# Expert rows gathered from the residual, the result written by plain scatter, and gathers moved behind the scatter on the GpSimd queue

## The chip, the cores and the metric

The kernel is one program on one core of a Trainium2 chip. The metric is device time in microseconds (us). Engines are named as in the profile: PE is TensorE, PEld its weight loads, DVE is VectorE, ACT is ScalarE, POOL is GpSimd, SP is SyncE, which only issues DMAs here.

## What is computed

One decoder layer, batch 1, 1024 tokens of width 1024, all in float32 precision:

```python
h = rms_norm(x, norm1_g)
# h @ w_in -> differential attention (4 heads) and chunked retention (4 heads), each projected
# to 1024 columns, merged by sigmoid gates, then one output projection:
x = x + merged @ w_out
h2 = rms_norm(x, norm2_g)
x = x + hier_moe(h2, ...)      # the part that the change is about

# hier_moe: top-1 of 4 groups, then top-2 of the 8 experts in that group
g_idx = argmax(h2 @ w_gr + b_gr);  p_g = softmax(...)[g_idx]
top_v, top_i = top_k(expert_logits_of_group, 2);  w = softmax(top_v) * p_g
# for each of a token's two experts e:
out += w * ((silu(h2 @ w_gate[e]) * (h2 @ w_up[e])) @ w_down[e])
```

There are 32 experts of inner width 512; 1024 tokens with two experts each make 2048 rows, 64 for an expert on average. `rms_norm(x, g)` is `x * rsqrt(mean(x*x) + eps) * g`.

## The kernel before, in words

Every engine has its own instruction stream, written out by hand, and waits on counting semaphores. Full precision is had by splitting each operand into a high part (ACT, `float32r` copy) and a low part (DVE, the difference), and by three matmuls for each product (`split3`, L105 to L107).

The stages, in order: (1) a prologue that norms the eight token tiles, turns them (`turn_tile`, PE L599) and splits them (`high_tile`, `low_tile`), interleaved with the first attention steps; each of steps 0 to 4 of head 0 begins with `turn_tile(s + 2)`; (2) four heads of attention and retention; (3) gates and branch projections; (4) the output projection in 16 half tiles (`out_proj`), with the residual added by DVE (`add_residual`, L1618) into the tile `x2`, and the router interleaved: sum of squares on ACT, `rstd2` on POOL, logits on PE, the choice of group and experts and the row tables on DVE; (5) the 32 experts.

In stage 4 POOL also multiplies `x2` by the gain of the second norm (`gain_half`, L1305), ACT scales the product by `rstd2` (L1152), and SP stores it as `h2_rows` in DRAM (`store_h2`) and `x2` itself as the start of the output (`store_x2`). `ids_rows` holds, for each of 128 places and each expert, the token id at that place, or an id out of bounds for an empty place; `w_rows` holds the routing weights in the same order. The 16 matmuls that sort the weights (L889) stand before the first expert on PE.

Stage 5 runs one expert a step, in the order of `expert_at`, which goes round the four groups; a token's two experts are in one group. A step `e` is:

- PE: 48 matmuls of gate and up (`run_gate_up(e)`), 8 transposes of the next expert's rows (`turn_x`, L562, `scores<-xe`), 24 matmuls of the last expert's down projection (`run_down(e - 1)`), 4 transposes of `hid` (L562, `turned<-hid`). PE runs in this order, and `turn_x` waits until the gather of expert `e + 1` has landed in `xe` (`xe_landed`).
- ACT: silu of the gate, `x_high` (`xeH`, one copy of 128x1024 out of PSUM, L1162), high parts of two weight pieces, `hid_high` (L1166), high parts of four weight pieces (L1158).
- DVE: `hidden` (L1768), low part of a weight piece (L1692), `x_low` (`xeL`, L1763), low of a piece, `rows_out(e - 1)` (`y` = result times weight, L1791), `hid_low` (L1772), low of four pieces.
- SP: 1 MB loads of six weight pieces an expert into ten slots; a load is issued when its slot has been used.
- POOL: `gather_rows(j + 3)` (L1324) as soon as `turn_x` has read the single `xe` tile (`xeT_done`), then `scatter_rows(j)` (L1332), which waits for `y` and adds the rows to the output in DRAM in the DMA itself (`compute_op=ALU.add`); a scatter waits for the scatter of the same group four experts earlier. `y` has two tiles.

In a step `e` of the loop over the experts POOL therefore gathers the rows of expert `e + 2`, then scatters those of expert `e - 1`.

Of the kernel before, what the change touches and what calls it, by code (L numbers as in the profile page):

```python
# [34 lines left out]
R_DIFFS, R_WEIGHTS = 90, 99  # L35
# [74 lines left out]
def decoder_layer(nc, T):  # L110
    with ExitStack() as ctx:
# [43 lines left out]
        posf = small[:, 40:48]  # L155
        posi = sb("posi", [P, 8], I32)
# [86 lines left out]
        h2 = sb("h2", [P, 2, 1024], F32, at=R_A + 4 * KIB)  # L243
        x2_sq = sb("x2_sq", [P, 512], F32, at=R_A + 12 * KIB)
        g2_row = sb("g2_row", [P, 1024], F32, at=R_A + 14 * KIB)
# [17 lines left out]
        rt = region(oTH_at, oTH_end - 8 * KIB)  # L263
        consts_late.append(rt("consts_late", [P, N_CONST - LATE]))
        cur_at = oTH_end - 8 * KIB
# [13 lines left out]
        wsel = rt("wsel", [P, 8, 2])  # L279
        cur_ids = rt("cur_ids", [P, 1], I32)  # L280
        cur_w = rt("cur_w", [P, 1])
        rdead = region(cur_at, oTH_end)
        logits = rdead("logits", [P, N_TILES, 36])
        count_masks = rdead("count_masks", [P, 256], F32R)
        oh = rdead("oh", [P, 8, 2, 32])
        mask = rdead("mask", [P, 8, 32], F32R)
        before = rdead("before", [P, 9, 32], F32R)
        pick_lo = rt("pick_lo", [P, 2, 2, 128], F32R)
        keyid1 = rt("keyid1", [P, 8, 2, 32], F32R)
        pick_hi = sb("pick_hi", [P, 6, 2, 128], F32R, at=R_A + 18 * KIB)  # L290
        cur = sb("cur", [P, 1024], F32, at=cur_at)

        def pick(t, c):
            return pick_lo[:, t, c, :] if t < 2 else pick_hi[:, t - 2, c, :]

        rs = region(R_WORK + 16 * KIB, R_WORK + 20 * KIB)
        ids_rows = rs("ids_rows", [P, 256], I32)
        w_rows = rs("w_rows", [P, 256])
        counts_f = rs("counts_f", [P, 33])
        counts_i = rs("counts_i", [P, 33], I32)  # L300
        gdiff = rs("gdiff", [P, 8, 4])
        gexp = rs("gexp", [P, 8, 4])
        gsum = rs("gsum", [P, 8])
        pgrp = rs("pgrp", [P, 8])
        vdiff = rs("vdiff", [P, 8])
        vexp = rs("vexp", [P, 8])
        vden = rs("vden", [P, 8])
# [9 lines left out]
        keyid = [ro(f"keyid{i}", [P, 256], F32R) for i in range(2)]  # L317
        key_w = [ro(f"key_w{i}", [P, 256]) for i in range(2)]
# [7 lines left out]
        xe = sb("xe", [P, 1024], F32, at=R_A)  # L326
# [6 lines left out]
        ys = [sb("y0", [P, 1024], F32, at=R_A + 20 * KIB), sb("y1", [P, 1024], F32, at=cur_at + 4 * KIB)]  # L333
# [6 lines left out]
        h2_dram = nc.dram_tensor("h2_rows", (1024, 1024), F32, kind="Internal").ap()  # L340
# [8 lines left out]
        h2_v = h2_dram.rearrange("(i p) d -> p i d", p=P)  # L349
# [10 lines left out]
        def x_bank(i, half):  # L360
# [12 lines left out]
            wD_landed0 wD_landed1 wD_high wD_low mH mL d_done x2_done g2_in router_in wrg_done n2_sq n2_rstd h2_gained h2_done x2T_done x2T_out lg_done logit_done h2_stored0 h2_stored1 masks_out  # L373
# [3 lines left out]
            hidH_done hidL_done y_out scattered0 scattered1 scattered2 scattered3 x2_stored cur_landed rows_weighed head_consts xe_zero v_w v_hi v_lo""".split()  # L377
# [55 lines left out]
        def _(sp):  # L433
# [46 lines left out]
            def load_router():  # L480
# [5 lines left out]
                             allow_slow_non_contiguous=True).then_inc(S["router_in"], DMA)  # L486

# [15 lines left out]
            sp.dma_start(g2_row[:], T["norm2_g"][0].partition_broadcast(P)).then_inc(S["g2_in"], DMA)  # L503
# [15 lines left out]
            def store_h2(i):  # L519
                sp.wait_ge(S["h2_done"], i + 1)  # L520
                sp.dma_start(h2_v[:, i, :], h2[:, i % 2, :]).then_inc(S[f"h2_stored{i % 2}"], DMA)

            def store_x2(i):
                sp.dma_start(out_v[:, i, :], x2[:, i, :]).then_inc(S["x2_stored"], DMA)

# [1322 lines left out]
```

## Time and profile before

| | us |
|---|---|
| median of 3 runs | 1512.54 (1512.49 to 1513.16) |
| the profiled execution, its own time | 1517.33 |
| its span, first to last instruction | 1515.4 |

| engine | busy us | share of the span |
|---|---|---|
| PE | 1438.9 | 95% |
| DVE | 1010.9 | 67% |
| ACT | 769.4 | 51% |
| POOL | 389.9 | 26% |

The experts take the last 612 us of the span, from about 903 us on. In a line of the timeline the columns are: start, duration, engine, source line, operation, output<-inputs, shapes, count, and in brackets the idle time before it and who ended it. Starts of consecutive instructions lie closer together than durations, since they overlap in the engine's pipeline; where the text adds up a sequence on one engine it goes by starts. A line of a stretch gives its bounds, its length, busy us and count of PE, PEld, DVE, ACT and POOL, then the granted TensorE clock (1.00 is 2.4 GHz, 0.50 is 1.2 GHz), the DMA engines' busy share and GB/s.

### The profile page before, as it was taken

How to read it: one execution, taken by the hardware profiler on the slowest of the kernel's cores; microseconds unless marked ns; L12 is line 12 of the kernel's file. 1: busy time of each engine (PE TensorE's matmuls, PEld its weight loads, DVE VectorE, ACT ScalarE, POOL GpSimd, SP SyncE). 2: the span in 40 equal slices, each digit the busy share in tenths (PEclk: the TensorE clock that was granted, in tenths of full speed). 3: DMA queues.
4: the chain of work that ended last, by engine and by line, in shares of the span. 5: the costliest groups of instructions: out<-in, count | busy, mean ns of one | idle time of the engine just before them, and what ended most of it. 6: DMA issues, size and time to landing. Idle time of an engine off the chain costs nothing.

```text
span 1515.4 us, 19199 instructions
## 1 busy us (share of the span) xinstructions
PE 1438.9 (95%) x7296; PEld 1206.0 (80%) x7297; DVE 1010.9 (67%) x1433; ACT 769.4 (51%) x1091; POOL 389.9 (26%) x448
## 2 busy tenths in 40 slices
PE   4899999999999999999999979999999999999995
PEld 4788888888888788888888867888888787887874
DVE  6764664664674533434332867999999898998884
ACT  5553453353453322323232436677777777767771
POOL 2224424424424300000001421333322121322411
PEclk9999999999999999999999979999999999999998
DMA  6110210210210233453341469999999999999981
GB/s 205 34 43 1 60 43 1 60 42 1 60 43 1 78 90 84 114 155 84 83 187 56 167 237 373 363 374 382 375 377 374 369 356 375 354 380 361 373 322 26
DMA packets 129996, 282.68 MB, mean 187 GB/s; under 512 B 15728, under 2 KB 94704, under 8 KB 105328
## 3 DMA queue, kind: packets, MB, share of 16 engines
q1 hardware_dynamic: 119216, 264.31, 47.9%
q0 software_dynamic: 9216, 16.81, 4.5%
q8 instruction: 60, 0.98, 0.3%
q10 hardware_dynamic: 1472, 0.32, 0.1%
q14 instruction: 32, 0.26, 0.1%
HBM read 273.00 MB, written 25.17 MB: 197 GB/s over the span
## 4 chain that ended last, share of the span: by engine, by line
PE 71%; DMA 12%; DVE 9%; issue 4%; POOL 2%; ACT 1%; SPq 0%; POOLq 0%; DVEq 0%; ACTq 0%
PE proj L105 14%; PE proj L107 14%; PE proj L106 13%; DMA w_slot<-in_w_up 11%; PE scores L105 5%; PE scores L107 5%; PE scores L106 5%; DVE w_low L1692 2%; PE outs L750 2%; PE scores L686 2%; PE turned L105 1%; PE turned L107 1%; PE turned L106 1%; DVE xeL L1763 1%; PE scores L562 1%
## 5 line engine op out<-in xcount | busy, mean ns | idle before, releaser
L1692 DVE TENSOR_TENSOR w_low<-w_slot,w_high 128x2048 fp32r<-128x2048 f32 x192 | 430.6, 2284 | 1.1 <-ACT w_high L1158 1.0
L1158 ACT ACTIVATE w_high<-w_slot 128x2048 fp32r<-128x2048 f32 x190 | 360.2, 1915 | 107.3 <-DMA w_slot<-in_w_up 42.9
L105 PE MATMUL proj<-w_high,xeH 128*128 128x512 f32 x512 | 206.6, 404 | 13.0 <-DVE xeL L1763 9.1
L107 PE MATMUL proj<-w_high,xeL 128*128 128x512 f32 x512 | 202.4, 395 | 0.0
L106 PE MATMUL proj<-w_low,xeH 128*128 128x512 f32 x512 | 202.2, 395 | 0.0
L1332 POOL DMA_INDIRECT out<-y,ids_rows x32 | 105.6, 3299 | 227.6 <-DVE y L1791 227.6
L105 PEld LDWEIGHTS proj<-w_high,xeH 128*128 128x128 f32 x512 | 97.8, 191 | 38.7 <-issue 11.3
L966 ACT ACTIVATE wCH<-wC_in 128x1024 fp32r<-128x1024 f32 x48 | 47.6, 1052 | 155.3 <-DMA wC_in<-in_w_branch_b 155.3
L1387 DVE TENSOR_TENSOR wCL<-wC_in,wCH 128x1024 fp32r<-128x1024 f32 x48 | 56.9, 1237 | 91.8 <-ACT wCH L966 91.8
L1324 POOL DMA_INDIRECT xe<-h_rows,ids_rows x32 | 58.3, 1823 | 230.8 <-PE scores L562 213.3
L107 PEld LDWEIGHTS proj<-w_high,xeL 128*128 128x128 f32 x512 | 97.8, 191 | 21.4
L106 PEld LDWEIGHTS proj<-w_low,xeH 128*128 128x128 f32 x512 | 97.9, 191 | 19.5
L105 PE MATMUL proj<-wBH,hTH 128*128 128x512 f32 x256 | 111.5, 436 | 0.0
L105 PE MATMUL scores<-w_high,hidH 128*128 128x512 f32 x256 | 103.7, 405 | 4.9 <-DVE w_low L1692 4.9
L105 PE MATMUL proj<-wAH,hTH 128*128 128x384 f32 x256 | 98.1, 383 | 4.0 <-DVE wAL L1382 4.0
L107 PE MATMUL proj<-wBH,hTL 128*128 128x512 f32 x256 | 101.1, 395 | 0.0
L107 PE MATMUL scores<-w_high,hidL 128*128 128x512 f32 x256 | 100.9, 394 | 0.0
L106 PE MATMUL scores<-w_low,hidH 128*128 128x512 f32 x256 | 100.7, 393 | 0.0
L106 PE MATMUL proj<-wBL,hTH 128*128 128x512 f32 x256 | 100.3, 392 | 0.0
L107 PE MATMUL proj<-wAH,hTL 128*128 128x384 f32 x256 | 86.6, 338 | 0.0
L106 PE MATMUL proj<-wAL,hTH 128*128 128x384 f32 x256 | 86.3, 337 | 0.0
L105 PEld LDWEIGHTS scores<-w_high,hidH 128*128 128x128 f32 x256 | 48.9, 191 | 14.3 <-issue 5.1
(277 smaller groups left out, 3091.2 us busy)
## 6 DMA issues: line engine op xcount, KB each, us to landing
w_slot<-in_w_gate SPq DMA_DIRECT2D x64, 1024.0 KB, 17.3
w_slot<-in_w_up SPq DMA_DIRECT2D x64, 1024.0 KB, 17.5
w_slot<-in_w_down SPq DMA_DIRECT2D x64, 1024.0 KB, 17.4
wC_in<-in_w_in SPq DMA_DIRECT2D x32, 512.0 KB, 5.0
wB_in<-in_w_in SPq DMA_DIRECT2D x16, 512.0 KB, 6.3
wA_in<-in_w_in SPq DMA_DIRECT2D x12, 512.0 KB, 5.8
x_all<-in_x SPq DMA_DIRECT2D x4, 1024.0 KB, 8.4
wC_in<-in_w_branch_a SPq DMA_DIRECT2D x16, 256.0 KB, 5.7
```

The lines of the kernel that those rows point to most:

```text
L105: pe.matmul(out, lh, rh, start=start, stop=False)
L106: pe.matmul(out, lh, rl, start=False, stop=False)
L107: return pe.matmul(out, ll, rh, start=False, stop=stop)
L562: last = pe.transpose(dst[:, k * 128:(k + 1) * 128], src_rows[:, DS(k, 128, step=step)], ident)
L686: pe.matmul(SC[:, c, t0 * 128:t1 * 128], q_part[r, 0, :], k_part[r, 1 + t0:1 + t1, :].rearrange("p a b -> p (a b)"), start=q_part is qkTH ...
L750: last = pe.matmul(OB[:, 0:128], aT[:, j, :], V[:, j, :], start=(j == 0), stop=(j == i2))
L966: act.activation(wCH[sub][:, piece * 8:piece * 8 + 8, :], wC_in[sub][:, piece * 8:piece * 8 + 8, :], ACT.Copy).then_inc(S["wC_high"], 1)
L1158: act.activation(w_high[slot][:], w_in6[slot][:], ACT.Copy).then_inc(S["w_split"], 1)
L1324: pool.indirect_dma_start(out=xe[:], out_offset=None, in_=h2_dram, in_offset=bass.IndirectOffsetOnAxis(ap=ids_rows[:, expert_at(j):expert_ ...
L1332: pool.indirect_dma_start(out=out_rows, out_offset=bass.IndirectOffsetOnAxis(ap=ids_rows[:, expert_at(j):expert_at(j) + 1], axis=0), in_=y ...
L1387: dve.tensor_tensor(wCL[sub][:, r, :], wC_in[sub][:, r, :], wCH[sub][:, r, :].bitcast(F32), ALU.subtract).then_inc(S["wC_low"], 1)
L1692: dve.tensor_tensor(w_low[slot][:], w_in6[slot][:], w_high[slot][:].bitcast(F32), ALU.subtract).then_inc(S["w_lows"], 1)
```

## The change

1. `h2_rows` is gone. Only `x2` is stored, once into a DRAM tensor `x2_rows` and once as the output's start. `gain_half` on POOL and the scaling on ACT in stage 4 go.
2. The gather reads raw `x2` rows. The norm's gain is applied after the turn: `x_high` becomes eight ACT copies of 128x128 with a per-partition scale (`x_scaled`) into a new SBUF tile `xs`, and then one copy of 128x1024 into `xeH`; `x_low` subtracts from `xs` in place of PSUM. `rstd2` enters by the scale of the silu (`r_rows`) and by the routing weights.
3. `xe` has three tiles. `rows_out` is `y = result * weight + xe`, with one `y` tile, and the scatter is a plain write of the rows.
4. For a token's second visit `xe` must hold the sum so far: `gather_again` fetches from the output, by `ids2_rows` (only second visits are in bounds), over the same `xe` tile, after the scatter four experts earlier.
5. POOL's order in the expert loop is now: scatter of expert `r - 1`, gather of expert `r + 2`, second gather of expert `r + 1`. The gather of `r + 2` goes into the `xe` tile that `rows_out(r - 1)` has read.
6. The matmuls that sort the weights come after `run_gate_up(0)`, 96 columns wide in place of 32 (weights, `rstd2`, second-visit ids), and the DVE work for them (`weigh`) after the first low parts. The silu of expert 0 waits for their result.
7. ACT's order in a step: the high part of piece 1 moves from the end of the step before to behind `x_high`, and `hid_high` comes before piece 3.
8. In head 0, `turn_tile(s + 2)` moves from the start of step `s` to its end, and `high_tile`, `low_tile` into the next step.

```diff
+        xe = [sb("xe0", [P, 1024], F32, at=R_A), sb("xe1", ...), sb("xe2", ...)]
@@ SP
-            def store_h2(i):
-                sp.wait_ge(S["h2_done"], i + 1)
-                sp.dma_start(h2_v[:, i, :], h2[:, i % 2, :])...
             def store_x2(i):
-                sp.dma_start(out_v[:, i, :], x2[:, i, :]).then_inc(S["x2_stored"], DMA)
+                sp.wait_ge(S["x2_done"], 9 + i)
+                sp.dma_start(x2_v[:, i, :], x2[:, i, :]).then_inc(S["x2_stored"], DMA)
+                sp.dma_start(out_v[:, i, :], x2[:, i, :]).then_inc(S["out_stored"], DMA)
@@ PE, head_steps
-                    if h == 0 and s < 5:
-                        turn_tile(s + 2)
...
-                    if h == 0 and s == 4:
-                        turn_tile(7)
+                    if h == 0 and s <= 4:
+                        if s:
+                            pe.wait_ge(S["negged"], s)
+                        turn_tile(s + 2 if s < 4 else 7)
@@ PE, experts
-            pe.wait_ge(S["route_step"], R_WEIGHTS)   # and the 16 matmuls, 32 columns wide
...
             for e in range(N_EXP):
                 pe.wait_ge(S["hid_done"], e)
                 run_gate_up(e)
+                if e == 0:
+                    weigh_rows()                     # 16 matmuls, 96 columns wide
                 if e + 1 < N_EXP:
                     pe.wait_ge(S["xe_landed"], (e + 2) * DMA)
-                    turn_x()
+                    turn_x(e + 1)
@@ ACT
-            def x_high(value):
-                act.wait_ge(S["xeT_done"], value)
-                act.activation(xeH[:]..., SC[:, 0, :], ACT.Copy).then_inc(S["xeH_done"], 1)
+            def x_scaled(turned, value, ks, count):
+                act.wait_ge(S[turned], value)
...
+                for k in ks:
+                    act.activation(xs[:, k, :], SC[:, 0, k * 128:(k + 1) * 128], ACT.Copy, scale=g2x[:, k:k + 1]).then_inc(S["xs_done"], 1)
+            def x_high(value, count=None):
+                x_scaled("xeT_done", value, range(8), count)
+                act.wait_ge(S["xs_done"], value * 8)
+                act.activation(xeH[:], xs[:], ACT.Copy).then_inc(S["xeH_done"], 1)
...
                 if e + 1 < N_EXP:
-                    x_high(e + 2)
+                    x_high(e + 2, e + 1)
+                    if e:
+                        high_piece(use_of(e + 1, 1))
                     high_piece(use_of(e + 1, 2))
+                hid_high(e + 1)
+                if e + 1 < N_EXP:
                     high_piece(use_of(e + 1, 3))
-                hid_high(e + 1)
@@ POOL
             gather_rows(0)
-            pool.wait_ge(S["xeT_done"], 1)
+            pool.wait_ge(S["xe_landed"], DMA)
             gather_rows(1)
-            pool.wait_ge(S["xeT_done"], 2)
+            pool.wait_ge(S["rows_weighed"], 3)
+            pool.wait_ge(S["xe_landed"], 2 * DMA)
             gather_rows(2)
-            for j in range(N_EXP):
-                if j + 3 < N_EXP:
-                    pool.wait_ge(S["xeT_done"], j + 3)
-                    gather_rows(j + 3)
-                scatter_rows(j)
+            for r in range(1, N_EXP + 1):
+                scatter_rows(r - 1)                  # waits for y_out of r - 1, plain write
+                if r + 2 < N_EXP:
+                    gather_rows(r + 2)
+                if N_GROUPS <= r + 1 < N_EXP:
+                    gather_again(r + 1)              # waits for scatter of r - 3, reads the output
@@ DVE
             def rows_out(e):
...
-                dve.tensor_scalar(ys[e % 2][:], SC[:, 1, :], w_rows[...], None, ALU.mult)
+                dve.scalar_tensor_tensor(y[:], SC[:, 1, :], w_rows[...], xe[e % 3][:], ALU.mult, ALU.add)
```

## Rows read from the trace of the kernel before

**Rows 1.** The page, part 1: busy time, share of the span, instructions.

```profile
PE 1438.9 (95%) x7296; PEld 1206.0 (80%) x7297; DVE 1010.9 (67%) x1433; ACT 769.4 (51%) x1091; POOL 389.9 (26%) x448
```

**Rows 2.** A stretch among the experts: engines, clock, DMA share, GB/s.

```profile
1300.00:1400.00 100.00, 97.44 (x457) 80.47 (x456) 91.60 (x56) 73.05 (x50) 27.10 (x12) 1.00 1.00 371
```

**Rows 3.** DMA queues from 920 to 1100 us: packets, MB, share of 16 engines.

```profile
q1 hardware_dynamic: 8460, 61.61, 87.6%
q0 software_dynamic: 2736, 4.90, 10.5%
```

**Rows 4.** Timeline, PE: turn of the next rows, turn of `hid`, the next step's turn; first and last such turn used.

```profile
1021.53 1.04 PE L562 MATMUL scores<-consts,xe 128*128 128x128 f32 x8
...
1027.89 0.63 PE L562 MATMUL turned<-consts,hid 128*128 128x128 f32 x4
...
1039.30 0.49 PE L562 MATMUL scores<-consts,xe 128*128 128x128 f32 x3
...
932.66 0.71 PE L562 MATMUL scores<-consts,xe 128*128 128x128 f32 x5
...
1463.64 0.60 PE L562 MATMUL scores<-consts,xe 128*128 128x128 f32 x4
```

**Rows 5.** Timeline, DVE, in that step.

```profile
1025.16 1.22 DVE L1763 TENSOR_TENSOR xeL<-scores,xeH 128x1024 fp32r<-128x1024 f32 x1
1026.30 2.28 DVE L1692 TENSOR_TENSOR w_low<-w_slot,w_high 128x2048 fp32r<-128x2048 f32 x1
1028.50 1.28 DVE L1791 TENSOR_SCALAR y<-scores,w_rows 128x1024 f32<-128x1024 f32 x1
1029.69 0.68 DVE L1772 TENSOR_TENSOR hidL<-turned,hidH 128x512 fp32r<-128x512 f32 x1
1030.29 8.89 DVE L1692 TENSOR_TENSOR w_low<-w_slot,w_high 128x2048 fp32r<-128x2048 f32 x4
```

**Rows 6.** Timeline, ACT: that step; then two scaled copies of 128x128 in a row.

```profile
1022.61 1.03 ACT L1162 ACTIVATE xeH<-scores 128x1024 fp32r<-128x1024 f32 x1 [0.28 <-PE scores L562]
...
117.55 0.37 ACT L1008 ACTIVATE qkS<-proj,head_c 128x128 f32<-128x128 f32 x1 [2.06 <-PE outs L709]
117.81 0.36 ACT L1010 ACTIVATE qkS<-proj,head_c 128x128 f32<-128x128 f32 x1
```

**Rows 7.** Timeline, POOL: the first gather, a gather and a scatter in that step, a later gather.

```profile
892.20 1.32 POOL L1324 DMA_INDIRECT xe<-h_rows,ids_rows  x1 [6.62 <-issue]
...
1023.34 2.82 POOL L1324 DMA_INDIRECT xe<-h_rows,ids_rows  x1 [7.08 <-PE scores L562]
1030.60 3.44 POOL L1332 DMA_INDIRECT out<-y,ids_rows  x1 [4.43 <-DVE y L1791]
...
1112.21 1.04 POOL L1324 DMA_INDIRECT xe<-h_rows,ids_rows  x1 [7.08 <-PE scores L562]
```

**Rows 8.** DMA issues, us to landing: the gather of 892.20, the gather of 1023.34.

```profile
xe<-h_rows,ids_rows POOLq DMA_INDIRECT x1, 4.6
...
xe<-h_rows,ids_rows POOLq DMA_INDIRECT x1, 10.2
```

**Rows 9.** Stretches near the end: PE idle, then PE at work; columns as in rows 2.

```profile
1491.30:1496.10 4.80, 0.00 (x0) 0.00 (x1) 3.78 (x4) 4.15 (x3) 1.55 (x1) 0.84 0.16 16
1496.10:1501.40 5.30, 5.27 (x13) 4.15 (x14) 2.08 (x1) 0.00 (x0) 0.00 (x0) 0.50 0.11 22
```

**Rows 10.** Chain and timeline, PE: the weight sort, the first gate matmul.

```profile
894.46 7.00 PE scores L889 x32
...
903.87 0.77 PE L105 MATMUL proj<-w_high,xeH 128*128 128x512 f32 x1 [0.65 <-DVE xeL L1778]
```

**Rows 11.** Timeline, DVE: the same cast in two router tiles.

```profile
882.51 0.94 DVE L1668 CAST eidx<-itop 128x2 f32<-128x2 uint32 x1
...
887.36 0.17 DVE L1668 CAST eidx<-itop 128x2 f32<-128x2 uint32 x1
```

**Rows 12.** Waits from 24 to 70 us: total us, times, longest.

```profile
PE scores L599 <- DVE x_all L1528: 11.4, 6, 3.2
```

More of the change, by code:

```diff
@@ L155, in decoder_layer @@
         posf = small[:, 40:48]
+        g2x = small[:, 48:56]
         posi = sb("posi", [P, 8], I32)
@@ L1178, in _ @@
             for half, turned, done in ((0, "x0_T", "x0_H"), (1, "xeT_done", "xeH_done")):
-                act.wait_ge(S[turned], 1)
-                act.activation(xeH[:, 4 * half:4 * half + 4, :].rearrange("p a b -> p (a b)"), bank(half), ACT.Copy
-                               ).then_inc(S[done], 1)
+                ks = slice(4 * half, 4 * half + 4)
+                x_scaled(turned, 1, range(4 * half, 4 * half + 4), None)
+                act.wait_ge(S["xs_done"], 4 * half + 4)
+                act.activation(xeH[:, ks, :], xs[:, ks, :], ACT.Copy).then_inc(S[done], 1)
             for c in (0, 1):
@@ L1316, in _, with ids_of @@
             pool.wait_ge(S["lg_done"], 16)
[L1317 removed]
+            pool.memset(xe[0][:], 0.0).then_inc(S["xe_zero"], 1)
             pool.wait_ge(S["xe_zero"], 1)
[L1319 to L1320 removed]
+            pool.wait_ge(S["x2_stored"], N_TILES * DMA)
             pool.wait_ge(S["tables_done"], 1)
+            def ids_of(table, j):
+                return bass.IndirectOffsetOnAxis(ap=table[:, expert_at(j):expert_at(j) + 1], axis=0)
@@ L1360, in block_moves @@
                                         bounds_check=1023, oob_is_err=False).then_inc(S["cur_landed"], DMA)
-                pool.wait_ge(S["cur_landed"], rows)
+                pool.wait_ge(S["cur_landed"], DMA)
+                pool.indirect_dma_start(out=xe[1][:], out_offset=None, in_=out_rows, in_offset=again,
+                                        bounds_check=1023, oob_is_err=False).then_inc(S["cur_landed"], DMA)
+                pool.wait_ge(S["cur_landed"], 2 * DMA)
                 pool.wait_ge(S["y_out"], results)
-                pool.tensor_tensor(ys[0][:], ys[0][:], cur[:], ALU.add).then_inc(S["idx_copied"], 1)
@@ L1370, in tables_ready @@
+                pool.wait_ge(S["idx_copied"], 5)
+                pool.indirect_dma_start(out=out_rows, out_offset=first, in_=y[:], in_offset=None,
+                                        bounds_check=1023, oob_is_err=False).then_inc(S["scattered"], DMA)
+                pool.wait_ge(S["scattered"], back)
             def tables_ready():
-                for g in range(N_GROUPS):
-                    pool.wait_ge(S[f"scattered{g}"], DMA * (N_EXP // N_GROUPS))
-                pool.wait_ge(S["tables_done"], 4)
+                pool.wait_ge(S["scattered"], DMA * N_EXP)
@@ L1821, in block_lows @@
                 hid_low(n + (N_EXP + 1))
-            for g in range(N_GROUPS):
-                dve.wait_ge(S[f"scattered{g}"], DMA * (N_EXP // N_GROUPS))
+            dve.wait_ge(S["scattered"], DMA * N_EXP)
             overflow(dve, block_lows, all_tables)
```

293 lines of the change are left out of this document (151 added, 142 removed).

## The prediction

> **What bounds the kernel now.** I read the page first: PE is busy 95% of the span [rows 1], so a gain must come from PE's waits or from fewer matmuls. The change takes no matmul out, and most of it lies among the experts, the last 612 us. There three resources are near their limit at once: from 1300 to 1400 us PE is busy 97.4 of 100 us, DVE 91.6, and the DMA engines' share is 1.00 [rows 2]. The queues split that: of 180 us the weights take 87.6% and POOL's gathers and scatters 10.5% [rows 3], that is 18.9 us for 10 gathers and 9 scatters, 1.0 us each.
>
> Then the step. It is best read from one turn of the next expert's rows to the next: 1021.53 to 1039.30, 17.77 us, which is PE without a gap. Over 29 steps, from 932.66 to 1463.64, the mean is 18.31 us; the 0.54 us between are DMA-bound steps [rows 4]. In such a step the gather starts 1.8 us after the turn starts and lands 10.2 us later, at 12.0 [rows 7, 8], so it has 5.8 us to spare before the next turn. This slack is what the change spends.
>
> **The experts after the change.** The gather of expert `r + 2` stood in front of the scatter and waited only for a turn. Now it stands behind the scatter of `r - 1`, which waits for `y(r - 1)`, and `y(r - 1)` waits for a down projection that PE runs behind the turn of `r + 1`. PE's next turn is that of `r + 2` and needs this gather. So turn, down or split, `y`, scatter issue, gather issue, landing, next turn is a closed loop, once a step. Its length, from the start of a turn:
>
> - `xeH` started at 1.08 (1022.61 less 1021.53). Now eight scaled copies start there. Two such copies start 0.26 us apart and take 0.36 [rows 6]: 7 x 0.26 + 0.36 = 2.18, to 3.26. Then the copy into `xeH`, 1.03, to 4.3.
> - The high part of piece 1 now follows `xeH` on ACT. It starts at 3.26 + 0.93 = 4.2 and takes 1.9 (an estimate from 2048 columns at the rate of the 1024-column copy, 0.93 a start), to 6.1. DVE does `xeL` from 4.3 and is free at 5.4, so it waits 0.7 us for piece 1, whose low part takes 2.20 (1026.30 to 1028.50), to 8.3 [rows 5, 6].
> - `y` starts at 8.3; before it started at 7.0. With `xe` as a third operand it is not in the trace; I take the 1.28 us of now. The bounds are 1.2, the rate of the two-operand `xeL`, and 1.6, an estimate that adds a quarter. It ends at 9.6. The down projection ends at 6.4 (turn of `hid`, 1027.89) and is not what `y` waits for.
> - POOL starts 0.8 us after `y` ends (1029.78 to 1030.60), at 10.4. By then DVE is in the first of four low parts, at 10.1. In the trace the scatter's issue takes 3.44 us there and ends 3.75 us after the first low part began, whereas a gather issue that met none took 1.04 and one that met a low part 2.82 [rows 5, 7]. Scatter issued at 13.85. A plain write may be issued faster than an add; that only makes POOL meet the second low part sooner. It ends at 14.5, and the gather's issue ended 1.0 after such an end (1026.16 against 1025.16): 15.5.
> - From the end of the issue to landing: 10.2 - 2.82 = 7.4 us with weights moving, 4.6 - 1.32 = 3.3 us with the queues empty [rows 7, 8]. I take 7.4, since the weight loads go on: six pieces a step are still asked for as PE uses slots, the last two of them at about 15 and 18.
> - PE starts 0.1 later: 15.5 + 7.4 + 0.1 = 23.0 us a step.
>
> PE's own work ends at 17.8, so it idles 5.2 us in front of each turn. Against 18.31 this is +4.7 us in each of 29 steps (the turns of experts 3 to 31): **+136 us**. With the 3.3 us instead, the step is 18.9 and the cost +17 us.
>
> What the change saves there is then covered. The scatter stops reading what it adds to: at best the scatters' whole 1.0 us of DMA a step, at worst nothing; the second gathers add up to 0.5 of such a transfer (1024 of 2048 rows), 0 to 0.6 us. DMA work is 98.1% of 180 us, 17.5 us a step, and a step of 23.0 us does not feel a us of it. Moving piece 1 behind `x_high` frees the silu from a late weight, which was worth at most the 0.54 us a step that is already counted in the 18.31. ACT gains 2.2 us a step (73 of 100 us busy now): covered by PE's idle time; without that cover it is the 1.3 us by which `y` comes later. The second gather is issued last, has more than a step until its `y`, and costs only POOL time, behind which nothing waits that is not counted. The single `y` tile waits for the scatter, which is issued at 13.85 and should land by 23 (3.44 us of issue and 8 to 9 after it would be an estimate from the gather's 7.4); the next `y` starts at 31.
>
> **The rest, in one sum.**
> - Prologue: PE waits 11.4 us in six turns for a normed tile [rows 12]. With the turn at the end of a step most of it goes, but the split then comes in the same step as its first use. Between 0 and -6; I take -2.
> - Stage 4: POOL's gain product leaves. The cast takes 0.94 us where POOL is at work and 0.17 after it [rows 11]; I read this as the two holding each other up. It matters where DVE is late, in two or three tiles and in the last chain: 0 to -5, taken -3. SP issues the same number of stores, sooner, and the router's ids do not wait for them.
> - First expert: the sort, 7.0 us, leaves PE's path [rows 10], but the rows landed only at 896.8 (892.20 + 4.6), so the first gate matmul can come some 3.4 us earlier. Behind gate and up 0 PE pays the sort again, three times as wide (4 to 7 us), then three small DVE copies and the silu, before `x_high(1)`. Net +3, between 0 and +8.
> - Last scatter without the add: -1, between 0 and -2.
>
> Profiled execution 1517.3 + 136 - 2 - 3 + 3 - 1 = 1650.3. It lies 4.8 us above the median of the runs, so the forecast for the median is **1645.5**. A `y` of 1.6 us would add 29 x 0.3 = 9 us, one of 1.2 take 2.
>
> The Trainium skill, page "DMA: Bandwidth & Descriptors", section "Queues, rings and completion order", says that a DMA engine goes round its queues a packet at a time. By this rule the gather's 7.4 us would not shrink with a shallower weight queue as long as one piece is moving, and the gather would stand behind the scatter issued just before it in the same ring, about 2 us later than I take. No row here shows the two close together.
>
> **The rivals.**
> 1. *The queues drain.* A step of 23 us needs 17.5 us of DMA, so the engines idle a quarter of the time and the landing comes nearer to 3.3 than 7.4 us. For it: the row of 4.6. Against: the loads issued at 15 and 18 move just when the gather does. A step of 19.9 is +46, total 1512.5 + 46 - 3 = 1555.
> 2. *The wait costs twice.* The gather lands behind the scatter: two transfers of 1.0 us sharing engines half and half with weights, +2.0 us, a step of 25.0. Or the clock falls: after 4.8 us without PE work, 13 matmuls ran at 0.50 for 5.3 us [rows 9], some 0.2 us more each, 2.6 us; with the slower turn the down projection then ends at about 9.6 instead of 6.4 and holds `y` 1.3 us, a step of 24.3. Against the clock: it needs the idle time, and slower work eats it. Between the two, +180 us: 1695. On this the skill's page "TensorE: Matmul & The Clock Gate", section on the HAM clock gate, says that the array is throttled to half rate when idle and released by activity; by it a gap of 5.2 us would bring the slow clock in most steps. The gap of 4.8 us agrees.
> 3. *The gather is not late* (the other side). Had it landed within the 17.8 us, the step would be bound by DVE: from `hid` at 0.83 to the end of its four low parts, 10.1 + 8.8 = 18.9, is 18.1 us, under today's 18.31: 29 x -0.2 = -6, total 1512.5 - 6 - 3 = 1503. It decides from issue plus landing below 17.7 - 13.85 = 3.9 us after the scatter's issue; the shortest seen is 4.6, with empty queues. The DMA share of 1.00 speaks against it.
> 4. *Savings and wait cancel*: the low bound of the loop (+17) with the prologue and stage 4 at their best gives about 1513 to 1520.
>
> **Chances.** Forecast 0.52 (1600 to 1675, steps of 21.5 to 24), rival 1 0.22, rival 2 0.18, rival 3 0.05, rival 4 0.03. The range 1550 to 1700 takes in rivals 1 and 2 about their centres. This kernel's measurement tells 0.2%, 3 us. Faster 0.05, same 0.03, slower 0.92.
>
> **What would show it.** In the profile after: PE idle in front of `turn_x` (released by the DMA into `xe`), 5 us in every step from expert 3 on; turns 23 us apart; POOL's gather starting within 1 us of its scatter's end; DMA share near 0.75; DVE waiting for ACT ahead of the low part of piece 1. The prediction is wrong if turns stay 18 us apart, or if PE's waits lie at `xeL` or at weight pieces instead.

## The result and the profile after: 11% slower, and the steps are 24 us long

| | before | after |
|---|---|---|
| median of 4 runs | 1512.67 (1512.49 to 1513.16) | 1679.14 (1678.03 to 1686.65) |
| ratio to before | | 1.1111, 95% interval 1.1084 to 1.1138 |
| profiled execution, its own time | 1517.33 | 1679.07 |
| its span | 1515.4 | 1677.0 |

The forecast was 1645.5 us with a range of 1550 to 1700. The sign, the place and the closed loop came out as predicted, and the time is inside the range; two terms of the loop did not (see below). The size was 33.6 us short: the time lies just outside the likeliest case's own range (1600 to 1675) and towards rival 2 (1695).

The first part of the page of the kernel after, with busy us, share and instruction count of each engine; it answers [rows 1]:

```profile
PE 1487.2 (89%) x7296; PEld 1239.2 (74%) x7297; DVE 1010.1 (60%) x1443; ACT 824.4 (49%) x1339; POOL 404.2 (24%) x460
```

PE has as many instructions as before and 48 us more busy time. The same matmuls took longer, which is a first sign of the clock. The waits of the whole span, by engine, line and what ended them (total us, times, longest):

```profile
PE scores L562 <- DMA xe<-x_rows,ids_rows: 124.2, 29, 5.5
DVE xeL L1796 <- ACT xeH L1175: 162.4, 31, 7.1
```

The first line is the new wait: 29 times, once in each step from expert 3 on, PE stands in front of `turn_x` for a gather. Before, PE had no wait for `xe`. The second shows DVE idle while that wait lasts.

The chain that ended last, over one step, shows the closed loop (start, us, what; some short pieces are left out):

```profile
1269.06 1.17 PE scores L562 x8
...
1270.25 2.18 ACT xs L1170 x8
...
1272.45 1.06 ACT xeH L1175
1273.51 1.82 ACT w_high L1162
...
1275.35 0.06 DVE w_low L1709
1275.41 2.15 issue
1277.56 1.29 DVE y L1821
...
1282.84 9.90 DMA xe<-x_rows,ids_rows
...
1292.79 1.17 PE scores L562 x8
```

From one turn to the next the chain goes through the eight scaled copies, `xeH`, the high and low parts of piece 1, `y`, POOL and the gather. The 9.90 us at 1282.84 contain the gather's own issue. POOL's part is better seen in its timeline:

```profile
1279.67 2.87 POOL L1344 DMA_INDIRECT out<-y,ids_rows  x1 [16.47 <-DVE y L1821]
1282.84 1.88 POOL L1332 DMA_INDIRECT xe<-x_rows,ids_rows  x1 [0.30 <-issue]
1285.03 1.86 POOL L1339 DMA_INDIRECT xe<-out,ids_rows  x1 [0.31 <-issue]
```

In [rows 7] POOL issued the gather 1.8 us after the turn's start. Now scatter, gather and second gather are issued back to back from 10.6 us after it on.

The same 400 us in the middle of the experts as stretches, first of before, then of after (bounds, length, busy us and count of PE, PEld, DVE, ACT, POOL, granted clock, DMA share, GB/s). [rows 2] had 100 us of them. Before:

```profile
1000.00:1400.00 400.00, 391.71 (x1829) 324.21 (x1828) 365.57 (x219) 288.93 (x196) 107.71 (x44) 1.00 0.99 370
```

After:

```profile
1000.00:1400.00 400.00, 328.41 (x1393) 268.46 (x1394) 280.59 (x167) 254.52 (x286) 106.55 (x49) 0.91 0.79 286
```

PE is busy 82% of the time where it was busy 98%, the DMA engines have a fifth of their time free, and the clock is 0.91.

**Where the 161.6 us of span went.** The turn of expert 2's rows starts at 930.21 (before: 932.66 [rows 4]) and the last turn at 1627.48 (before: 1463.64). Between them lie 29 steps: 697.3 against 531.0 us, so **+166.3**, 24.04 us a step against 18.31. Ahead of them the change gained 2.4 us, and behind them 2.3 (49.5 us to the end of the span against 51.8). The sum is 161.6, the difference of the spans. Everything that costs is in the loop.

### The profile page after: what moved, and what is told of

It is laid out like the page before. It is cut to its first block, busy times and chain, and to the rows that moved or that the text cites. A ratio compares the mean times of both kernels' runs of the same rounds, so it can differ in the third digit from the quotient of the medians.

```text
span 1677.0 us, 19511 instructions
## 1 busy us (share of the span) xinstructions
PE 1487.2 (89%) x7296; PEld 1239.2 (74%) x7297; DVE 1010.1 (60%) x1443; ACT 824.4 (49%) x1339; POOL 404.2 (24%) x460
## 4 chain that ended last, share of the span: by engine, by line
PE 54%; DMA 17%; issue 10%; ACT 9%; DVE 5%; POOL 2%; POOLq 0%; DVEq 0%; ACTq 0%
DMA xe<-x_rows,ids_rows 17%; PE proj L105 9%; PE proj L107 9%; PE proj L106 9%; ACT xs L1170 4%; PE scores L105 3%; PE scores L106 3%; PE scores L107 3%; ACT w_high L1162 3%; PE scores L562 3%; DVE y L1821 2%; PE outs L751 2%; PE scores L684 2%; ACT xeH L1175 2%; PE turned L105 1%
## 5 line engine op out<-in xcount | busy, mean ns | idle before, releaser
L1162 ACT ACTIVATE w_high<-w_slot 128x2048 fp32r<-128x2048 f32 x190 | 349.5, 1905 | 4.1 <-DMA w_slot<-in_w_up 3.7
L1344 POOL DMA_INDIRECT out<-y,ids_rows x32 | 88.1, 2753 | 544.7 <-DVE y L1821 544.7
L562 PE MATMUL scores<-consts,xe 128*128 128x128 f32 x248 | 46.4, 345 | 124.2 <-DMA xe<-x_rows,ids_rows 124.2
L1170 ACT ACTIVATE xs<-scores,small 128x128 f32<-128x128 f32 x256 | 69.6, 382 | 154.7 <-PE scores L562 148.7
L562 PEld LDWEIGHTS scores<-consts,xe 128*128 128x128 f32 x248 | 37.5, 204 | 136.5 <-DMA xe<-x_rows,ids_rows 136.4
L1796 DVE TENSOR_TENSOR xeL<-xs,xeH 128x1024 fp32r<-128x1024 f32 x31 | 38.0, 1225 | 162.4 <-ACT xeH L1175 162.4
L105 PE MATMUL scores<-w_high,hidH 128*128 128x512 f32 x256 | 122.1, 477 | 4.9 <-DVE w_low L1709 4.9
L106 PE MATMUL scores<-w_low,hidH 128*128 128x512 f32 x256 | 117.4, 459 | 0.0
L107 PE MATMUL scores<-w_high,hidL 128*128 128x512 f32 x256 | 114.8, 448 | 0.0
```

Of the source, the lines that this page charges most:

```text
L105: pe.matmul(out, lh, rh, start=start, stop=False)
L106: pe.matmul(out, lh, rl, start=False, stop=False)
L107: return pe.matmul(out, ll, rh, start=False, stop=stop)
L562: last = pe.transpose(dst[:, k * 128:(k + 1) * 128], src_rows[:, DS(k, 128, step=step)], ident)
L1162: act.activation(w_high[slot][:], w_in6[slot][:], ACT.Copy).then_inc(S["w_split"], 1)
L1170: act.activation(xs[:, k, :], SC[:, 0, k * 128:(k + 1) * 128], ACT.Copy, scale=g2x[:, k:k + 1]).then_inc(S["xs_done"], 1)
```

## The experiments

Eleven kernels ran. "After" means the changed kernel at 1679.14 us. Each kernel was timed beside before, whose median then was 1512.4 to 1515.6 us; ratios are to that. The step is the mean over the 29 steps from the turn of expert 2 to that of expert 31, in the profiled execution, and so are `y` and POOL's points, which are us from the start of a turn as in the prediction. A landing is counted from the end of the gather's issue.

My theory after the comparison was: the whole loss is the loop, and its 24.04 us are (a) POOL's order, (b) a landing made longer by the scatter that is issued just before, (c) a little slow clock. The rivals: the landing is long because the weights move, whatever POOL does; the clock is the main cost; the loss is partly extra work (second gathers, scaled copies).

### 1. The gather issued first

```diff
             for r in range(1, N_EXP + 1):
-                scatter_rows(r - 1)
                 if r + 2 < N_EXP:
+                    pool.wait_ge(S["y_out"], r + FREE)
                     gather_rows(r + 2)
+                scatter_rows(r - 1)
```

> The changed kernel with one thing moved: POOL issues the gather of expert r + 2 before the scatter of r - 1; both still wait for y(r - 1), as the gather needs the xe tile that y has read. Theory (the closed loop turn, y, scatter issue, gather issue, landing, next turn): the loop loses the scatter's issue, 2.9 us, and the gap behind it, while the gather meets the first low part as the scatter did: turns 24.0 - 2.2 = 21.8 us apart, some 1615 us. If the gather's 8.0 us from issue to landing also hold a wait behind the scatter in the same ring, another 1 to 2 us go: 20 to 21 us, 1560 to 1595. Rival (the new data path, eight scaled copies and the three-operand y, is what costs): no change, 1679.

Measured: 1570.21 us (1567.79 to 1573.07), ratio 1.0379 (1.0361 to 1.0397). The step is 20.34 us. Both wait for the same `y`; only the order of two issues differs, and 109 us, 3.7 us a step, are gone. 2.5 of them lie ahead of the landing: the gather's issue ends at 13.56 us from the turn in place of 16.05, of which 0.3 is a `y` that starts sooner (8.6 in place of 8.9). From there to the next turn it is 6.8 us where it was 8.0, which is the other 1.2. So a third of the gain is not POOL's time at all; it lies in the transfer. PE's waits for a gather are down to this (whole span, total us, times, longest):

```profile
PE scores L562 <- DMA xe<-x_rows,ids_rows: 49.0, 27, 3.3
```

### 2. A fourth tile, so that the gather does not wait for y

`y` is written in place over the `xe` tile that it reads, and the old `y` tile becomes a fourth `xe`. The gather of `r + 2` then waits for the scatter of `r - 2`, issued in the step before, and both gathers are issued ahead of the scatter. The tile and this order are one edit here; they were not tried apart.

```diff
-                dve.scalar_tensor_tensor(y[:], ..., xe[e % 3][:], ALU.mult, ALU.add)
+                dve.scalar_tensor_tensor(xe[e % 4][:], ..., xe[e % 4][:], ALU.mult, ALU.add)
 ...
+                    if r >= 2:
+                        pool.wait_ge(S["scattered"], DMA * (r - 1))
+                    pool.wait_ge(S["xe_landed"], DMA * (r + 2))
                     gather_rows(r + 2)
                 if N_GROUPS <= r + 1 < N_EXP:
                     gather_again(r + 1)
+                scatter_rows(r - 1)
```

> The changed kernel with the loop opened: y is written in place over its xe tile, its old tile becomes a fourth xe tile, so the gather of r + 2 waits only until the scatter of r - 2 has landed and is issued at the start of a step, as in the kernel before. All arithmetic of the change stays. Theory: PE no longer waits for xe; turns 18.1 to 18.5 us apart, 1500 to 1515 us. Rival (data path or extra traffic costs): most of the 166 us stays, over 1600.

Measured: 1505.29 us (1503.53 to 1505.62), ratio 0.9940 (0.9923 to 0.9956). The loop is open, and the whole loss is gone together with 0.6%. This is the lowest median of the study, and faster than before. POOL still waits for a landing in each step, 8.3 us on average, but the gather starts at 3.6 us from the turn and lands at 12.5, early enough. PE has no wait for `xe` left. Its stretch from 940 to 1200:

```profile
940.00:1200.00 260.00, 259.33 (x1204) 212.01 (x1203) 243.79 (x145) 219.37 (x242) 78.28 (x42) 1.00 1.00 377
```

PE is busy 259.33 of 260 us, the clock is 1.00, the DMA share 1.00. It still does everything else that the change brought: the second gathers, the plain scatter, the scaled copies. The step is 18.13 us. What is left of waits on the way to PE is, once a step, a weight load that waits for DVE's low part (same stretch):

```profile
PEld proj L105 <- DVE w_low L1712: 7.0, 15, 0.5
```

### 3. The kernel before, with the two issues swapped

```diff
             for j in range(N_EXP):
+                scatter_rows(j)
                 if j + 3 < N_EXP:
                     pool.wait_ge(S["xeT_done"], j + 3)
                     gather_rows(j + 3)
-                scatter_rows(j)
```

> The kernel before with one thing moved: on POOL scatter j now stands in front of gather j + 3. Nothing else of the change. Theory: y ends 8.3 after the turn, the scatter's issue at 12.5, the gather's at some 14.7, landing 7.4 to 8 later: turns 22 to 22.7 us apart, 1620 to 1640 us. Rival (data path or traffic): 1513, no change.

Measured: 1719.24 us (1709.53 to 1721.33), ratio 1.1337 (1.13 to 1.1375). This one edit alone makes before worse than the whole change does. My number was 80 to 100 us too low. The step is 25.38 us: `y` starts at 8.6, POOL issues the scatter for 3.4 us, the gather's issue ends at 15.8, and it then lands after 9.6 us. Two things were not in my sum. First, DVE had no piece 1 to wait for, but waited for the down projection (waits of the whole span):

```profile
DVE y L1791 <- PE scores L107: 74.6, 31, 6.0
```

Second, the landing behind an adding scatter is longer than the 7.4 us I had used. Experiments 5 and 6 take these apart. (The expectation of experiment 5 puts these waits at 46.7 us; the trace has the 74.6 above.)

### 4. PE kept busy during the wait

```diff
                 if e + 1 < N_EXP:
+                    if e >= 2:
+                        for i in range(34):
+                            pe.transpose(OB[:, 0:128], ident, ident)
                     pe.wait_ge(S["xe_landed"], (e + 2) * DMA)
```

> The changed kernel with 34 idle transposes of the identity into a PSUM bank that nobody reads, in front of each turn from expert 3 on, some 4.0 us of PE work in the wait. Theory: y is held by the low part of piece 1 (in the trace y starts as that ends, 0.4 us after the down projection), so a full clock in the down projection changes nothing: 1676 to 1682. Rival (the clock takes part in the loop): the down projection ends earlier and takes y with it, 0.5 to 1.3 us a step, 1640 to 1665.

Measured: 1661.70 us (1660.46 to 1663.62), ratio 1.0976 (1.0958 to 1.0995), 17.4 us less than after. PE does 3.9 us of useless work a step and the kernel gets faster, at a mean clock of 0.985 against 0.948. My theory said that the slow clock is hidden; it is not quite. The time lies in the rival's range, though not by the rival's path, the down projection. The timelines say how. In 12 of after's 29 steps the turn itself runs slowly from end to end, like this one:

```profile
1050.49 1.97 PE L562 MATMUL scores<-consts,xe 128*128 128x128 f32 x8 [4.49 <-DMA xe<-x_rows,ids_rows]
```

It takes 1.97 us where the turn at 1269.06 takes 1.16. Everything behind it moves by that 0.8 us: in those 12 steps `y` starts at 9.3 to 9.4 us, in the others at 8.4 to 8.9. That is 10 us of the 17.4. In the kernel with the idle transposes `y` starts at 8.4 to 8.5 in all 29 steps. Some 5 us more are a landing of 7.78 in place of 7.95 us, which I can't explain.

### 5. The swapped kernel before, with PE kept busy

The two edits above together.

> The kernel before with scatter j ahead of gather j + 3, which took 1719 us, and 34 idle transposes of 128x128 on PE ahead of each turn from expert 3 on, inside the wait. They tell the clock's part of those 206 us. Theory: in that kernel the down projection at the slow clock held y (46.7 us of waits for it on DVE), so the clock lies in the loop; with PE kept busy a step falls by 1.5 to 2.5 us, and the time by 45 to 70 us to 1650 to 1675. Rival: the whole excess is the gather standing behind the adding scatter; then the time stays above 1700.

Measured: 1665.52 us (1657.65 to 1668.41), ratio 1.1018 (1.0995 to 1.1040). The clock is 53.7 us of that kernel's 206. `y` starts at 6.8 us in place of 8.6, since the down projection no longer runs at 1.2 GHz. The stretch from 1000 to 1400 us, first without and then with the idle transposes, has the clock at 0.88 and at 1.00:

```profile
1000.00:1400.00 400.00, 311.90 (x1315) 256.57 (x1314) 264.98 (x158) 202.53 (x141) 71.87 (x31) 0.88 0.76 268
```

```profile
1000.00:1400.00 400.00, 376.49 (x2058) 322.08 (x2057) 292.13 (x173) 223.72 (x156) 81.34 (x34) 1.00 0.84 297
```

With the clock out of the way the step is still 23.37 us, and its landing 9.0 us behind an issue that ends at 14.3.

### 6. A scatter that writes nothing

The scatters are issued as in after, but from a column of ids that are all out of bounds.

```diff
-                pool.indirect_dma_start(out=out_rows, out_offset=ids_of(ids_rows, j), in_=y[:], ...
+                pool.indirect_dma_start(out=out_rows, out_offset=ids_of(ids_rows[:, 32:64], j), in_=y[:], ...
```

> The kernel after, with every id of the first-pass scatters out of bounds, so that POOL issues each scatter as before but no row is written (it leaves out the experts' results in the output; the second gathers read the residual alone). The question is what the 8.0 us from the end of the gather's issue to its landing consist of. Theory: some 1.7 us of them are the gather standing behind the rows of the scatter issued just before it on the same queue (with the gather issued first it took 6.3 us). Then the landing falls to 6.3 to 6.5, a step to 22.4, and the time to about 1679 - 29 x 1.6 = 1632 us, if the issue still takes 2.9 us. Rival: the landing is long only because weight loads move; then it stays at 8.0 and the time within 5 us of 1679.

Measured: 1583.52 us (1574.51 to 1589.02), ratio 1.0459 (1.0413 to 1.0505), 95.6 us less than after; I expected 47. The step is 20.75 us. POOL's durations did not move, and the gather's issue ends at 15.8 us from the turn, but the landing behind it fell from 8.0 to 4.9 us. POOL in one step:

```profile
1254.03 2.87 POOL L1344 DMA_INDIRECT out<-y,ids_rows  x1 [14.08 <-DVE y L1823]
1257.20 1.88 POOL L1332 DMA_INDIRECT xe<-x_rows,ids_rows  x1 [0.30 <-issue]
```

In the tile's own view, from 1000 to 1400 us, both kinds of gather together, issue included, first after:

```profile
DMA to landing us min/median/max: 9.1/10.2/11.7
```

and then with the empty scatter:

```profile
DMA to landing us min/median/max: 5.2/7.6/10.3
```

So without the rows of the scatter in front the landing is 3.1 us shorter. What is left varies from 3.3 us, as long as the landing with empty queues [rows 8], to 7.2 us, about the one with full queues. But the queues are not empty in it. These are the DMA queues (packets, MB, share of the 16 engines) during the shortest landing of this kernel, from 1367.26 to 1370.56 us, which took 3.30 us:

```profile
q1 hardware_dynamic: 131, 0.94, 75.1%
q0 software_dynamic: 288, 0.28, 25.8%
```

and during the landing of 7.4 us in before, from 1026.16 to 1033.54 us:

```profile
q1 hardware_dynamic: 361, 2.62, 92.3%
q0 software_dynamic: 144, 0.26, 9.1%
```

The weights move in both, and the engines are full in both; POOL's queue has 26% of them in one and 9% in the other for about the same bytes. The engines are 94% or more busy during each landing of after, too, with 79% for the weights on average: after's idle fifth of DMA time lies elsewhere in the step. So rival 1's landing, nearer to 3.3 than 7.4 us, is seen here, but not its mechanism, queues that drain. What gives the gather the larger share is not shown.

### 7. No second gather

```diff
-                if N_GROUPS <= r + 1 < N_EXP:
-                    gather_again(r + 1)
```

> The kernel after without the second gathers (it leaves out the first visit's part for tokens that come a second time). Theory of the prediction: they are issued last, behind nothing that the loop needs, so the time stays within 5 us of 1679. Rival: the second gather of one step is still in the DMA engines, or holds POOL, when the next step's scatter is due; then a step loses up to its 1.9 us of issue and its rows, 29 x 1 = 30 us at most, to about 1650.

Measured: 1676.96 us (1675.85 to 1682.34), ratio 1.1098 (1.1072 to 1.1125). That is 2.2 us less than after, step 24.03. 28 issues and half as many more rows cost nothing in this loop, as predicted.

### 8 and 9. One copy in place of the eight scaled ones, without and with PE kept busy

```diff
-                for k in ks:
-                    act.activation(xs[:, k, :], SC[:, 0, k * 128:(k + 1) * 128], ACT.Copy, scale=g2x[:, k:k + 1]).then_inc(S["xs_done"], 1)
+                n = len(ks)
+                act.activation(xs[:, ks[0]:ks[0] + n, :]..., SC[:, 0, ks[0] * 128:(ks[0] + n) * 128], ACT.Copy).then_inc(S["xs_done"], n)
```

> The kernel after with the eight scaled copies into xs replaced by one copy of 128x1024 without the gain (it leaves the second norm's gain out of the expert input). The copy takes about 1.0 us where the eight take 2.2, so xeH, xeL, piece 1 and y come about 1.2 us earlier in the loop. If y is held by DVE's low part of piece 1, as predicted, a step shrinks by 1.2 us and the time falls by 29 x 1.2 = 35 us to about 1644. Rival: y is held by the down projection at the slow clock (its last matmul ended 0.4 us ahead of y), so only 0.4 us a step come back: about 1667.

> The kernel after with both edits: 34 idle transposes of 128x128 on PE ahead of each turn from expert 3 on, and the eight scaled copies replaced by one (it leaves the second norm's gain out of the expert input). One copy alone gave 10 us, since the down projection at the slow clock, which ends 8 us after the turn's start, then held y. Theory: with the clock kept up the down projection ends by about 7 and y comes 1.2 us earlier than with the idle transposes alone (1661.7 us), so the time is 1661.7 - 29 x 1.2 = 1627 us, within 8. Rival: the copies are not in the loop at all, and the time stays within 10 us of 1652 (the two gains of 17 and 10 us added to 1679).

Measured: 1669.28 us (1665.14 to 1669.54), ratio 1.1027 (1.1005 to 1.1050) with one copy alone; 1631.77 us (1628.39 to 1635.02), ratio 1.0774 (1.0754 to 1.0794) with both. One copy alone gives 10 us, near the rival's number (7 of them in the 29 steps, 2 ahead of them); added to the idle transposes it gives 30. In the first kernel DVE had a new wait (from 940 to 1570 us):

```profile
DVE y L1821 <- PE scores L107: 13.8, 19, 1.1
```

This answers what stood open: at the slow clock the down projection ends 8.2 us after the turn's start in most steps, and as soon as DVE is ready earlier than that, it is what `y` waits for. With PE kept busy `y` starts at 7.4, the step is 22.45 against 23.50 with the idle transposes alone, and the copies are worth some 1.0 of the 1.2 us expected. They are in the loop, and a second holder of `y` stood just behind them.

### 10. The changed kernel with before's traffic

`compute_op=ALU.add` again, `y` as result times weight in two tiles, no second gather, and the gather ahead of the scatter, waiting only for a turn and for the gather before it.

> The kernel after with the experts' traffic of before: the scatter adds the rows again, y is the weighted result alone in two tiles, there is no second gather, and the gather of expert r + 2 goes ahead of the scatter of r - 1 and waits only for a turn and for the gather before it. Raw rows, the scaled copies, the later sort, stage 4 and the prologue stay as changed. Theory: the +166 us lie wholly in the loop through y and the gather, and outside it the change gains some 11 us up to the first gate matmul; so this takes 1512.5 - 11 + 0 to 5 = 1502 to 1507 us. Rival: the scaled copies and the later piece 1 cost something by themselves in a step that DMA and DVE fill; then it is at or above 1513.

Measured: 1510.65 us (1509.33 to 1511.62), ratio 0.9967 (0.9954 to 0.9979). The loss is gone again. The gain of 5 us is just below the 5.5 to 10.5 expected, and 1510.65 lies between the range of the theory and the rival's 1513. I had taken the 11 us gained at the first gate matmul and not followed them to expert 2's turn, where 9 of them had been lost again (see the next section). From there on the steps average 18.31 us, as before. Early ones are 18.11, one like the other, where before's were 17.77 [rows 4], and DVE now waits twice a step for ACT (from 1000 to 1400 us):

```profile
DVE w_low L1711 <- ACT w_high L1162: 12.8, 22, 0.6
DVE xeL L1798 <- ACT xeH L1175: 10.7, 22, 0.6
```

That is the price of the scaled copies and of the later piece 1, 0.34 us a step, and it shows only as long as DMA does not bind.

The program's order is gather, scatter, but POOL waits in the scatter for `y`, so each gather is in fact issued right behind a scatter, at the same place in the step as in after:

```profile
1049.60 3.38 POOL L1344 DMA_INDIRECT out<-y,ids_rows  x1 [13.08 <-DVE y L1821]
1053.28 1.35 POOL L1332 DMA_INDIRECT xe<-x_rows,ids_rows  x1 [0.30 <-issue]
```

It lands 10.6 us behind its issue, at 1065.2 (the mean of this kernel, 10.9 us, is the longest of the study), and PE does not wait: it is the gather for the turn after the next, at 1075.3. So neither the place behind the scatter nor a long landing costs anything by itself. They cost when the gather is for the very next turn.

### 11. The kernel before with the prologue's part alone

`turn_tile` at the end of a step of head 0, `high_tile` and `low_tile` in the next step; nothing else.

> The kernel before with the prologue's part of the change alone: the turn of a tile at the end of a step of head 0, its split in the next step. In the traces the last projection of head 0 ends 4 to 6 us earlier after the change. Theory: the experts start that much earlier and keep it, so the time is 1512.5 - 5 = 1507.5 us, between 1506 and 1510. Rival (the prediction's own value): about -2 us; or nothing, if DMA-bound steps take it back.

Measured: 1508.46 us (1507.15 to 1510.12), ratio 0.9952 (0.9938 to 0.9965): -7 us. In its waits the seven for a normed tile, 24.7 us in all in before, are one, the first tile's:

```profile
PE scores L599 <- DVE x_all L1531: 13.5, 1, 13.5
```

## Why the prediction held in direction and fell short in size

**What was right.** The step around the loop, and that the loss lies in it alone. PE idles in front of `turn_x` for a gather in each step from expert 3 on, 4.1 us at 1269.06 against 5.2 predicted (PE's slower matmuls fill a part). POOL's gather starts 0.30 us behind its scatter. In the step at 1269.06 DVE waits 0.58 us for ACT ahead of the low part of piece 1 (0.7 predicted). The DMA share is 0.79 (0.75). A new `y` took 1.28 us, as taken. The loop, term by term, means over the steps from the start of a turn:

| | predicted | after |
|---|---|---|
| y starts | 8.3 | 8.9 (8.5 at the full clock) |
| scatter's issue starts | 10.4 | 11.0 |
| scatter's issue ends | 13.85 | 13.9 |
| gather's issue ends | 15.5 | 16.05 |
| landing behind it | 7.4 (+0.1) | 8.0 |
| step | 23.0 | 24.0 |

**The term that was mis-sized: the landing.** The prediction took 7.4 us "since the weight loads go on". The 8.0 measured look like a small miss, but experiment 6 shows two errors that nearly cancel. Without the scatter's rows in front the landing is 4.9 us, not 7.4. The scatter in front adds 3.1 us, which the sum left out. The split is approximate, as the landing also shortens from kernel to kernel with the DMA share of the 400 us stretch: 7.5 us in before (share 0.99), 6.6 with the gather first (0.94), 4.9 with the empty scatter (0.89). The prediction had both and put them elsewhere: the drained queues in rival 1 (1555), the scatter in front in rival 2 (1695), each as if it came alone. What it said against rival 1, that weight loads move just when the gather does, held; that the landing then stays at 7.4 us did not. On the second the Trainium skill, page "DMA: Bandwidth & Descriptors", section "Two DMAs through the same engine are not ordered", says that within one queue of one DMA engine the descriptors start in order; the traces agree, with 3.1 us for plain rows. For adding rows they show 9.0 us of landing in all (experiment 5), 4.1 more than behind an empty scatter, though the kernels of these two numbers differ in more than this. What the prediction drew from the Trainium skill's section "Queues, rings and completion order" on the same page, that the gather's time would not shrink with a shallower weight queue as long as one piece is moving, is not borne out: it went down to 3.30 us in a step where weights took 75.1% of the engines throughout.

**The term that was left out: the clock.** In the forecast it cost nothing. It cost 17.4 us (experiment 4), 0.6 us a step, more than half of what is missing in the 1.04 us. "The down projection ends 6.4 and is not what `y` waits for" fails in its first half. In the step at 1269.06 the turn of `hid` behind it starts at 8.06 (answering 1027.89 in [rows 4]) and its last matmul ends at 8.23, since its first matmuls run at 1.2 GHz:

```profile
1269.06:1273.70 4.64, 4.64 (x18) 3.82 (x18) 0.16 (x1) 3.42 (x10) 0.00 (x0) 0.63 0.45 187
1273.70:1292.79 19.09, 14.99 (x69) 12.12 (x67) 16.85 (x10) 11.92 (x8) 6.61 (x3) 1.00 0.89 313
```

The granted clock is 0.63 in the first 4.6 us after PE's idle stretch and 1.00 in the rest, as [rows 9] had it after a gap of 4.8 us. The second half of the sentence held in this step, by 0.3 us: piece 1 was still later, and `y` started at 8.50. (In two of the 29 steps, with a slow turn, the profile names the down projection as what `y` waited for, for at most 0.1 us.) Rival 2 expected the clock to act through the down projection, and it acted through the slow turn. In experiments 3 and 8, where DVE was ready sooner, it did act through the down projection.

**Issue.** The scatter's issue took 2.88 us, not 3.45, and the gather's 1.88 us behind a gap of 0.30, not 1.65 together. The two errors of 0.55 us cancel. The rest of the 0.5 us at "gather's issue ends" is the later `y`.

**The terms outside the loop** came to -4.7 us of span against -3 predicted, by terms that were each off:

- Prologue: -6.0 us in after's trace at the last gates (762.67 against 768.71) and -7 alone (experiment 11), not -2. The forecast took most of the 11.4 us of waits of [rows 12] back for the later split; nearly all of them went, and PE's new waits for the split tile are only 2.6 us (experiment 11). The end of its range was -6.
- Stage 4: the last router matmul comes at 876.6 against 884.3, of which 6.0 us are the prologue's, so -1.7 (-3 predicted, 0 to -5).
- First expert: the first gate matmul is 11.6 us earlier (892.30 against 903.87), yet expert 2's turn only 2.4. The 11.6 us contain 7.7 from ahead, so 3.9 were gained up to the first gate matmul (3.4 predicted), and 9.2 were lost behind it: net +5.3, not +3. The three terms give -2.4; the end of the kernel gave -2.3 where -1 was taken. PE behind the first gate:

```profile
906.02 3.71 PE L894 MATMUL scores<-sorted,picks 128*128 128x96 f32 x32
909.57 1.07 PE L562 MATMUL scores<-consts,xe 128*128 128x128 f32 x8
913.01 0.74 PE L562 MATMUL turned<-consts,hid 128*128 128x128 f32 x4 [2.37 <-DVE hid L1800]
916.79 0.76 PE L105 MATMUL proj<-w_high,xeH 128*128 128x512 f32 x1 [3.04 <-DVE xeL L1796]
```

The 3.71 us of sorting are as cheap as the bound of 4 said; the two idle stretches, 5.4 us, are the silu that waits for the sorted `rstd2`, and the eight copies behind it. ACT also loads a table there, ahead of the silu; before it did so at 907.47, inside a wait:

```profile
910.25 1.28 ACT L1186 ACT_TABLE_LOAD   x1 [11.54 <-DVE ids_rows L1732]
```

**The median.** The forecast subtracted 4.8 us, as before's profiled execution lay that far above its median. After's lay at its median. These 4.8 us are in the miss of 33.6; the other 28.8 are the 30 us of the loop less 1.7 outside it.

Rival 3 (the gather in time, a step of 18.1 us bound by DVE, 1503 us) was wrong for this kernel, and it is what experiments 2 and 10 measured when the gather was in time: steps of 18.13 and, in the first half, 18.11, 1505 and 1511 us. Rival 4 needed a landing of 3.3 us in each step; it was 8.0.

What stays open: why the landing without a scatter in front is 4.9 us in one kernel and 7.5 in another, though the DMA engines are full during both; why a full clock shortened it by 0.17 us; and how much of the difference between a landing behind plain and behind adding rows is the add.

## What to carry to other kernels

When a producer on an in-order queue is moved behind something that waits for the consumer's own step, write down the closed loop and add every term on it: the issue in front, and also the transfer in front on the same queue, worth 3.1 us here. A transfer's latency read at one load of the queues does not carry over to a kernel whose steps are longer; take it apart into what stands in front and what moves beside, and expect each to change by itself. Ask first for which turn the transfer is: the same place on POOL cost nothing where it served the turn after the next. If a buffer is what closes the loop, one more tile, here had for nothing by writing the result in place, with the order that it allows, is worth more than any term in it: 174 us.

## What the runs showed of the hardware beyond that

- Idle matmuls can pay: 34 transposes in each wait, 3.9 us of work that nobody reads, took 17 us off one kernel and 54 us off another; the matmuls after the wait ran at 2.4 in place of 1.2 GHz.
- An indirect scatter whose ids are all out of bounds takes POOL as long to issue as one that writes (2.87 us), and the gather behind it lands 3.1 us sooner.
- POOL's issue of the same kind of DMA varies: 2.9 us for the first behind `y`, whether scatter or gather (experiment 1), 1.9 us for the one behind it, 1.35 us for a gather behind an adding scatter of 3.4 us (experiment 10), 1.04 and 2.82 us for gathers of before [rows 7]. The cause was not tested.
- The DMA engines can be full beside a gather and still let it land in 3.3 or in 7.4 us (experiment 6).
